# Expert products of a mixture layer: bias by halves of the array, sigmoid from the banks

**Profiler page.** How to read it: one execution, slowest core, us unless ns; L and a number is a source line. 1 busy time by engine, 2 the same in 40 slices (tenths; PEclk the granted TensorE clock), 3 DMA queues, 4 the chain that set the end, 5 groups by cost and what they waited for, 6 DMA issues and landing times. The chain is left out here.

```text
span 3381.2 us, 41649 instructions
## 1 busy us (share of the span) xinstructions
PE 2986.6 (88%) x13705; PEld 2358.4 (70%) x13705; DVE 2264.6 (67%) x3153; ACT 1614.3 (48%) x2067; POOL 171.0 (5%) x98
## 2 busy tenths in 40 slices
PE   7767796389999999999999359889999998899998
PEld 5544565378888888888888247557888775578887
DVE  6546744389999999999999446455444555654444
ACT  5322332167777777777777132433222324432332
POOL 0000000201001000100100200000000000000000
PEclk9876658589999999999999669899999999999999
DMA  9300000379999999999999332113333321132332
GB/s 356 116 18 0 4 1 3 119 279 376 373 372 360 375 373 356 376 376 367 363 375 341 117 116 69 32 44 118 94 99 95 105 75 51 51 100 81 100 100 87
DMA packets 263300, 610.07 MB, mean 180 GB/s; under 512 B 21116, under 2 KB 113036, under 8 KB 263144
## 3 DMA queue, kind: packets, MB, share of 16 engines
q1 hardware_dynamic: 245712, 549.31, 44.9%
q0 software_dynamic: 10816, 37.11, 3.0%
q10 hardware_dynamic: 6648, 22.00, 1.6%
HBM read 583.10 MB, written 25.24 MB: 180 GB/s over the span
## 5 line engine op out<-in xcount | busy, mean ns | idle before, releaser
L1179 DVE TENSOR_TENSOR weights_low<-pieces,weights_high 128x1024 fp32r<-128x1024 f32 x768 | 914.7, 1216 | 56.0 <-ACT weights_high L1172 17.1
L1172 ACT ACTIVATE weights_high<-pieces 128x1024 fp32r<-128x1024 f32 x768 | 796.1, 1058 | 206.1 <-PE banks L373 203.6
L371 PE MATMUL banks<-weights_high,xT_high 128*128 128x512 f32 x1024 | 403.9, 394 | 0.0
L373 PE MATMUL banks<-weights_high,xT_low 128*128 128x512 f32 x1024 | 400.3, 391 | 0.0
L372 PE MATMUL banks<-weights_low,xT_high 128*128 128x512 f32 x1024 | 400.2, 391 | 0.0
L1875 ACT ACTIVATE weights_high<-pieces 128x1024 fp32r<-128x1024 f32 x192 | 201.0, 1054 | 358.9 <-DMA pieces<-in_w_up 257.9
L1879 DVE TENSOR_TENSOR weights_low<-pieces,weights_high 128x1024 fp32r<-128x1024 f32 x192 | 233.8, 1223 | 128.9 <-ACT weights_high L1875 127.5
L371 PE MATMUL banks<-hT_high,weights_high 128*128 128x512 f32 x704 | 282.9, 402 | 2.8 <-DVE hT_low L2808 2.8
L372 PE MATMUL banks<-hT_low,weights_high 128*128 128x512 f32 x704 | 275.3, 391 | 0.0
L373 PE MATMUL banks<-hT_high,weights_low 128*128 128x512 f32 x704 | 275.0, 391 | 0.0
L371 PEld LDWEIGHTS banks<-weights_high,xT_high 128*128 128x128 f32 x1024 | 193.2, 189 | 51.5 <-issue 12.2
(11 more groups left out here) (410 smaller groups left out, 4964.8 us busy)
## 6 DMA issues: line engine op xcount, KB each, us to landing
pieces<-in_w_mlp SPq DMA_DIRECT2D x768, 512.0 KB, 7.7
pieces<-in_w_up SPq DMA_DIRECT2D x64, 512.0 KB, 4.1
pieces<-in_w_down SPq DMA_DIRECT2D x64, 512.0 KB, 3.5
pieces<-in_w_in SPq DMA_DIRECT2D x56, 512.0 KB, 5.0
pieces<-in_w_ada SPq DMA_DIRECT2D x48, 512.0 KB, 8.8
expert_out<-y ACTq DMA_DIRECT2D x32, 512.0 KB, 7.2
pieces<-in_w_out SPq DMA_DIRECT2D x16, 512.0 KB, 4.4
pieces<-in_w_o SPq DMA_DIRECT2D x8, 512.0 KB, 5.2
```

What stands on the lines that cost most here:

```text
L371: nc.tensor.matmul(out, a[0], b[0], start=start, stop=False)
L373: return nc.tensor.matmul(out, a[1], b[0], start=False, stop=stop)
L1172: self.core.nc.scalar.activation(self.hi[:, c % E_PARTS, :], self.raw[:, c % E_RAW, :], ACT.Copy).then_inc(self.high.sem, 1)
L1179: self.core.nc.vector.tensor_tensor(self.lo[:, c % E_PARTS, :], self.raw[:, c % E_RAW, :], self.hi[:, c % E_PARTS, :], ALU.subtract).then_ ...
```

**Timings so far.**

| | us |
|---|---|
| median of 3 runs | 3383.8 |
| lowest, highest | 3382.6, 3386.2 |
| profiled execution | 3383.07 |
| span of its instructions | 3381.2 |
| first to last expert's sigmoid in it | 705.7 to 1853.7 |
| mean granted TensorE clock | 0.911 |
| TensorE busy | 2986.6 (88%) |
| VectorE busy | 2264.6 (67%) |
| ScalarE busy | 1614.3 (48%) |

**Reference program.**

```python
hid = xb @ w_mlp1[e] + b_mlp1[e]                 # 1024 -> 2048
glu = jnp.minimum(hid[..., ::2], 7.0)
lin = jnp.clip(hid[..., 1::2], -7.0, 7.0)
act = glu * jax.nn.sigmoid(1.702 * glu) * (lin + 1.0)
return act @ w_mlp2[e] + b_mlp2[e]               # 1024 -> 1024
```

**Patch.**

- Bias: `b_mlp1` is laid out on 128 partitions as four groups of 32. Partitions 0 to 63 hold the columns of the even banks and 64 to 127 those of the odd ones, in each half 32 rows with the high part and 32 with the low part. `expert_row` has 128 rows, so one matmul over 64 rows adds high and low part together: four matmuls in place of eight, alternately on partitions 0 to 63 and 64 to 127. The source is loaded with eight DMAs (four of the biases, four of a 32 x 32 identity).
- The 1 that is added to lin is put into the bias of the odd columns at the beginning.
- The sigmoid is computed from the banks, before any bound. The bound of glu is put on the product: glu times sigmoid is at most `GLU_MOST`. VectorE thus has lin (bounds 8 and -6), glu times sigmoid from the banks, and one instruction with bound and product, in place of four.
- ScalarE does the sigmoid before the copy of x, and writes `expert_row` after that copy.
- VectorE does one split of the next expert before it waits for the sigmoid.
- The gather index is written two experts ahead, behind the low part of x.
- TensorE waits for `lin_taken` and `glu_taken` in place of `hidden_taken`.

```diff
@@ tensor, hidden(e) @@
-                        pe.wait_ge(*hidden_taken(e))
+                        pe.wait_ge(*glu_taken(e))
+                        pe.wait_ge(*lin_taken(e))
                     for n in range(4):
-                        cols = slice(n * BANK, (n + 1) * BANK)
-                        nc.tensor.matmul(banks[:, n, :], chosen[:], b1[0][:, cols], start=True, stop=False)
-                        nc.tensor.matmul(banks[:, n, :], chosen[:], b1[1][:, cols], start=False, stop=False)
+                        rows = slice(n % 2 * 2 * E, (n % 2 + 1) * 2 * E)
+                        nc.tensor.matmul(banks[:, n, :], chosen[rows], b1[rows, n // 2, :], start=True, stop=False)
...
@@ scalar, body(e) @@
                     hidden_done = moe.through(moe.first_piece(e, last_first))
+                    act.wait_ge(*moe.used(hidden_done))
+                    if output:
+                        act.wait_ge(*act_ready(e))
+                    nc.scalar.activation(sg[:], pair[:, 0, :], ACT.Sigmoid, scale=1.702).then_inc(sigmoid_ready.sem, 1)
                     if not last:
-                        copy_x(e + 1, hidden_done)
-                    act.wait_ge(*glu_ready(e + 1))
-                    nc.scalar.activation(sg[:], glu, ACT.Sigmoid, scale=1.702).then_inc(sigmoid_ready.sem, 1)
+                        copy_x(e + 1)
+                        choose(e + 1)
                     for k in range(E_PARTS):
                         moe.split_high(act, (e + 1, k - W2_PIECES))
...
@@ vector, body(e) @@
-                    if not last and output:
-                        index(e + 1, 1 - q, h + (1 if q else 0), True)
...
-                    dve.wait_ge(*moe.used(moe.through(moe.first_piece(e, last_first))))
-                    nc.vector.tensor_scalar(glu, pair[:, 0, :], 7.0, None, ALU.min).then_inc(glu_ready.sem, 1)
-                    nc.vector.tensor_scalar(lin, pair[:, 1, :], 7.0, -7.0, ALU.min, ALU.max).then_inc(hidden_taken.sem, 1)
+                    moe.split_low(dve, (e + 1, -W2_PIECES))
+                    dve.wait_ge(*sigmoid_ready(e + 1))
+                    if output:
+                        dve.wait_ge(*act_ready(e))
+                    nc.vector.tensor_scalar(lin[:], pair[:, 1, :], 8.0, -6.0, ALU.min, ALU.max).then_inc(lin_taken.sem, 1)
+                    if output:
+                        dve.wait_ge(*act_turned(e))
+                    nc.vector.tensor_tensor(act_sb[:], pair[:, 0, :], sg[:], ALU.mult).then_inc(glu_taken.sem, 1)
                     if not last:
                         low_x(e + 1)
-                        choose(e + 1)
...
+                    if ahead:
+                        index(e + 2, q, h + 1)
+                    moe.split_low(dve, (e + 1, 1 - W2_PIECES))
+                    dve.wait_ge(*lin_taken(e + 1))
+                    dve.wait_ge(*glu_taken(e + 1))
+                    nc.vector.scalar_tensor_tensor(out=act_sb[:], in0=act_sb[:], scalar=GLU_MOST, in1=lin[:], op0=ALU.min, op1=ALU.mult).then_inc(act_ready.sem, 1)
+                    for k in range(2, E_PARTS):
                         moe.split_low(dve, (e + 1, k - W2_PIECES))
...
@@ vector, beginning of the stage @@
+                odd = b1_raw[:].rearrange("p i (n two) -> p i two n", two=2)[:, :, 1, :]
+                dve.wait_ge(*b1_full(16 * 8))
+                nc.vector.tensor_scalar(odd, odd, 1.0, None, ALU.add).then_inc(b1_open.sem, 1)
                 dve.wait_ge(*b1_high(1))
-                nc.vector.tensor_tensor(b1[1][:], b1_raw, b1[0][:], ALU.subtract).then_inc(b1_low.sem, 1)
+                for g in (1, 3):
+                    rows = slice(g * E, (g + 1) * E)
+                    last = nc.vector.tensor_tensor(b1[rows], b1_raw[rows], b1[rows], ALU.subtract)
+                last.then_inc(b1_low.sem, 1)
```

More of the change, by code:

```diff
@@ L1126 @@
 E_PARTS = 8
+GLU_MOST = float(7.0 / (1.0 + np.exp(-1.702 * 7.0)))
 class Moe:
@@ L1323, in experts_stage @@
         actT = [sb(n, [P, F // P, P], F32R) for n in ("actT_high", "actT_low")]
-        b1 = [sb(n, [E, 2 * F], F32R) for n in ("b1_high", "b1_low")]
-        hid, sg, act_sb, y = sb("hidden", [P, 2, F]), sb("sigmoid", [P, F]), sb("act", [P, F]), sb("y", [P, D])
-        idx, chosen = [sb(f"index_now{q}", [P, 1], I32) for q in range(2)], sb("expert_row", [E, P], F32R)
-        glu, lin = hid[:, 0, :], hid[:, 1, :]
-        b1_raw = hid[0:E].rearrange("e two n -> e (two n)")
+        b1 = sb("b1_parts", [P, 2, BANK], F32R)
+        four = sb("ident_four", [P, E])
+        lin, sg, act_sb, y = sb("lin", [P, F]), sb("sigmoid", [P, F]), sb("act", [P, F]), sb("y", [P, D])
+        idx, chosen = [sb(f"index_now{q}", [P, 1], I32) for q in range(2)], sb("expert_row", [P, P], F32R)
+        b1_raw = sb("b1_raw", [P, 2, BANK])
         banks = core.psum
@@ L1335, in _ @@
             def _(sp):
-                sp.dma_start(b1_raw, W["b_mlp1"][0]).then_inc(b1_full.sem, 16)
+                for g in range(4):
+                    rows = slice(g * E, (g + 1) * E)
+                    sp.dma_start(b1_raw[rows], W["b_mlp1"][0].rearrange("e (i two n) -> e i two n", two=2, n=BANK)[:, :, g // 2, :]).then_inc(b1_full.sem, 16)
+                    sp.dma_start(four[rows], W["ident"][0:E, 0:E]).then_inc(b1_full.sem, 16)
                 for k in range(E_RAW, W1_PIECES):
@@ L1428, in _, with choose, copy_x @@
             def _(act):
-                def copy_x(e, hidden_done):
+                def choose(e):
+                    nc.scalar.activation(chosen[:], four[:, bass.ds(e, 1)].broadcast_to([P, P]), ACT.Copy).then_inc(expert_chosen.sem, 1)
+                def copy_x(e):
                     act.wait_ge(*x_turned(e + 1))
-                    if hidden_done is not None:
-                        act.wait_ge(*moe.used(hidden_done))
                     nc.scalar.activation(xT[0][:], turned_banks, ACT.Copy).then_inc(xT_high.sem, 1)
@@ L1460, in body @@
                         copy_y(e - 1, reused)
-                act.wait_ge(*b1_full(16))
-                nc.scalar.activation(b1[0][:], b1_raw, ACT.Copy).then_inc(b1_high.sem, 1)
-                copy_x(0, None)
+                act.wait_ge(*b1_open(1))
+                nc.scalar.activation(b1[:], b1_raw[:], ACT.Copy).then_inc(b1_high.sem, 1)
+                choose(0)
+                copy_x(0)
                 for k in range(E_PARTS):
@@ L1477, in _, with index @@
             def _(dve):
-                def index(e, q, h, reused):
-                    if reused:
+                def index(e, q, h=None):
+                    if h is not None:
                         dve.wait_ge(*gathered[q](16 * h))
                     nc.vector.tensor_scalar(idx[q][:], moe.index[:, bass.ds(e * BLOCKS, 1)], 0, None, ALU.add).then_inc(index_ready.sem, 1)
-                def choose(e):
-                    nc.vector.tensor_scalar(chosen[:], core.ident[0:E, bass.ds(e, 1)].broadcast_to([E, P]), 0.0, None, ALU.add).then_inc(expert_chosen.sem, 1)
                 def low_x(e):
@@ L1488, in low_x, with body @@
                     nc.vector.tensor_tensor(xT[1][:], turned_banks, xT[0][:], ALU.subtract).then_inc(xT_low.sem, 1)
-                def body(e, q, h, last=False, output=True):
-                    if not last and output:
-                        index(e + 1, 1 - q, h + (1 if q else 0), True)
+                def body(e, q, h, last=False, output=True, ahead=True):
                     for k in range(W1_PIECES - E_PARTS, W1_PIECES):
@@ L1530, in _ @@
                 body(2, 0, 1)
-                with dve.Fori(1, (E - 2) // 2) as i:
+                with dve.Fori(1, (E - 4) // 2) as i:
                     body(2 * i + 1, 1, i)
                     body(2 * i + 2, 0, i + 1)
-                body(E - 1, 1, (E - 1) // 2, last=True)
-    for s in (index_ready, x_turned, xT_high, xT_low, hidden_taken, glu_ready, sigmoid_ready, pre_act, act_ready, act_turned, actT_high, actT_low, y_taken, expert_chosen):
+                body(E - 3, 1, (E - 3) // 2)
+                body(E - 2, 0, (E - 2) // 2, ahead=False)
+                body(E - 1, 1, (E - 1) // 2, last=True, ahead=False)
+    for s in (index_ready, x_turned, xT_high, xT_low, lin_taken, glu_taken, sigmoid_ready, act_ready, act_turned, actT_high, actT_low, y_taken, expert_chosen):
         s.passed(E)
@@ L1542, in experts_stage @@
         s.passed(16 * E // 2)
-    stored.passed(16 * E); b1_full.passed(16); b1_high.passed(1); b1_low.passed(1); begun.passed(E)
+    stored.passed(16 * E); b1_full.passed(16 * 8); b1_open.passed(1); b1_high.passed(1); b1_low.passed(1); begun.passed(E)
 def more_blocks_stage(core, W, moe, more):
```

24 lines of the change are left out of this document (6 added, 18 removed).

**Estimate beforehand.** TensorE was taken as the bound, VectorE and DMA close behind. Thirty cycles at 1.61 less give 48.3, plus 2.1 and 1.2, minus 1.5: 50.1 less than the profiled 3383.07, so 3334 us with the median's 0.7; range 3326 to 3351.

**Effect.** Faster: a run takes 1.5% less time than it did.

The changed kernel takes **3334.55 us** (median of 4 runs, 3326.96 to 3338.27), the kernel before 3385.01 beside it (4 runs): ratio 0.9847, 95% interval 0.9827 to 0.9867. Predicted were 3334 (3326 to 3351). The profiled execution took 3338.27, its span 3336.5, 44.7 less than the span before.

A forecast was written before the change was run, and what follows sets the result against it.

The forecast's parts named there:

- The bias, two slots: TensorE's bias matmuls: four in overlapping pairs, as attention's score matmuls do, take two slots, 0.47; 1.40 us less per expert.
- The wait for the activation, 0.21: TensorE between output and activation transposes: the shorter VectorE chain removes its wait, 0.21 us per expert, with 0.11 to spare.
- The 32.67: Time in us of an expert's 144 weight matmuls on TensorE at 0.227 each, out of 32.88 left of the cycle.
- Interval: Cycle of one expert on TensorE: 36.90 less 1.40 and 0.21, so 35.29 us.
- VectorE as the next bound, 35.06: VectorE's cycle per expert: 32.92 of steps, 0.21 for the index, 1.93 of waiting; fits under TensorE's by 0.23 us.
- The rival in which another engine takes the bound partway: VectorE or DMA stops the gain at a cycle between 35.6 and 36.4, say 3352 us; chance 0.09.
- DMA's 34.4 by share: Time the DMA engines need per expert, 0.96 x 36.90 / 1.03 = 34.4 us, under TensorE's 35.29.
- Gather, "nothing gained, nothing lost": Gather index written two experts ahead: worth nothing, since the gather was not waited for in the steady part.
- The beginning, 1.5 lost: Start of the experts' stage: later bias loads and a possibly later clock rise lose 0.6 to 3.6 us, taken as 1.5.
- Eight loads at 0.34: Bias loads on SP's queue at 0.34 us each to issue; the last issued 2.4 later, landing 3.05 after that.
- Expert 0's wait, 2.1 gained: Expert 0: TensorE's 10.23 us wait for the activation ends 0.75 sooner and the bias gains 1.4; 2.1 less.
- The sum: Thirty cycles at 1.61 give 48.3; with 2.1 and 1.2 gained and 1.5 lost, 50.1 us less.

The follow-up runs named there:

- second pass: The changed kernel with a second sigmoid pass on ScalarE right behind the first, into a spare buffer nobody reads: 3356.94 us.
- other order: The changed kernel with its four bias matmuls in the order of banks 0, 2, 1, 3, two of the same half next to each other: 3332.54 us.
- bias alone: The kernel before with only the bias on 64 partitions, four matmuls alternating between halves; row choice, activation chain, sigmoid and gather index as before: 3366.68 us, ratio 0.9943.

**Why the prediction was right, and where it was not.**

*The bias, two slots: right.* 1.40 less was forecast. From the first bias matmul to the first weights there were 2.05 and are 0.67, so 1.38 less. The kernel with the bias and the index alone has 36.90 - 35.59 = 1.31, because its wait for the activation grew by 0.07. One half against two is 0.47, no bias against two halves 35.33 - 34.46 = 0.87, which is two slots of 0.2325 and the two edges of 0.20 of the working. The score matmuls were the right row to go by.

*The wait for the activation, 0.21: right,* shown alone as 36.69. The 32.67 that it was told from needs steps of 0.227; the two rows named for it give 0.23, too coarse for a remainder of 0.21, so that run is the evidence. The margin is 0.38 instead of 0.11. ScalarE's bank reads step by 0.91 and not by 0.965, which gives 0.10, and the index costs VectorE 0.06 where the working had 0.21, which gives 0.15. The trace of the kernel before had that row:

```profile
1019.85 0.13 DVE L1481 TENSOR_SCALAR index_now<-token_of_slot 128x1 int32 x1
1019.90 7.30 DVE L1179 TENSOR_TENSOR weights_low<-pieces,weights_high 128x1024 fp32r<-128x1024 f32 x6
```

*Interval:* 35.29 forecast, 35.33 measured, so 29 intervals gave 45.3 and not 46.7.

*VectorE as the next bound, 35.06: wrong.* The text said itself that VectorE's wait swallows a delay, and yet added the wait of 1.93 to its work. The interval of 34.46 went below 35.06. What VectorE cannot do without is its work, 33.1 to 33.3; no run came near that. The rival in which another engine takes the bound partway was given more weight than VectorE deserved. DMA's 34.4 by share is neither shown nor refuted as a floor, since 34.46 lies above it; nothing waited for a load there. The 33.3 by bytes was not reached.

*Gather, "nothing gained, nothing lost": wrong.* That is true only of the old interval. Two things were overlooked: the rows' turn comes earlier with a shorter interval, and GpSimd's 3.36 to 4.54 was a hold that grows. Without this part the other two would have made the kernel 0.66% slower, a rival that the prediction doesn't have. The sum didn't suffer only because the part was in the change; that is luck.

*The beginning, 1.5 lost: mis-sized, 5.5.* "Eight loads at 0.34" is the step that failed. They went 0.6 apart (667.18 to 671.67), and the last was there 5.7 after its issue, not 3.05. VectorE's first step came at 677.39, 4.9 after the 672.5 of the working. The rest of that chain went as worked out, with the first bias at 681.44 for 676.6. Measured from the first transpose of x, the first weights come 4.8 later than before, which is most of the 5.5. Measured so, the clock rises 6.4 later, near the "up to 6" of the working.

*Expert 0's wait, 2.1 gained: mis-sized the other way, 4.7.* The wait itself fell by 0.95 (forecast 0.75), and the bias gave its 1.4. The rest is the clock. TensorE starts again behind the wait at 713.53 before and 718.92 after; in both kernels the granted clock goes from 0.50 to full near 724:

```profile
714.00:719.00 5.00, 5.00 (x16) 3.57 (x14) 5.00 (x5) 1.33 (x2) 0.00 (x0) 0.50 0.68 201
719.00:724.00 5.00, 5.00 (x13) 3.86 (x13) 2.09 (x4) 1.06 (x1) 0.94 (x1) 0.53 0.98 370
```

```profile
719.00:724.00 5.00, 5.00 (x17) 3.64 (x18) 5.00 (x5) 1.02 (x1) 0.00 (x0) 0.50 0.94 291
724.00:729.00 5.00, 5.00 (x24) 4.12 (x23) 5.00 (x5) 3.41 (x4) 0.00 (x0) 0.99 1.01 400
```

(the first block is of the kernel before, the second of after; columns as in the earlier trace rows). So 10.2 us at the 1.2 GHz level became 5.1, which is worth up to 2.5, and 0.95 + 1.4 + 2.5 = 4.8 against the 4.7. The price agrees with other kernels of this case that do the same work there: from the restart to the next transposes of x they take 25.08 where the clock rises 3.4 after the restart (second pass), 25.92 at 5.1 (other order) and 26.48 at 6.3 (bias alone). That both rises come near 724 is chance: over all kernels they lie between 715.3 and 728.6. Why the two kernels with eight bias matmuls stay 10.2 and 11.1 at the low level and all others 3.4 to 7.3 is not shown.

*The sum.* 50.1 forecast for the experts' stage, 47.8 measured: 4.0 too little charged at the beginning, 2.6 too little credited to expert 0, 1.4 too much for the intervals, 0.5 too little at the end. That these errors nearly cancel is luck. So is the rest: the profile is 44.7 shorter and the medians are 50.5 apart, since the stages outside vary by more than the 2.3, and the median is met to 0.6 us. What the working earned is the interval, 35.29 for 35.33.

**What to carry to other kernels.**

A part of a change that frees nothing today may be what lets the others pay: ask of every transfer when its rows are wanted after the interval has shrunk, not before. An engine's wait that moves with its own lateness is slack, not work, and has no place in its floor. Several small loads in place of one can cost their issue each and a later landing (eight did here, four did not); put them in an earlier stage.

**What the hardware showed beyond that.**

Four matmuls of 64 rows on two halves overlap two by two, in the order of halves 0, 1, 0, 1 and in 0, 0, 1, 1: 0.67 to the first weights in either, against 1.14 on one half. The same gather took GpSimd 1.08 to 14.76 us, by its place in VectorE's program. Eight small loads on one queue went 0.6 apart, where a single one had shown 0.34 and four in another layout 0.45. A ScalarE copy or sigmoid out of the banks takes 0.91 from start to start, a split out of SBUF 0.965; the sigmoid's stride of two cost nothing beside the plain copy (1.01 for both).
